# Seventeen loop orders for the half-size products and eight for the row tiles of a two-layer mixer trunk

**Profile.** How to read it: one execution, slowest core, us unless ns; L and a number is a source line. 1 busy time by engine, 2 the same in 40 slices (tenths; PEclk the granted TensorE clock), 3 DMA queues, 4 the chain that set the end, 5 groups by cost and what they waited for, 6 DMA issues and landing times.

```text
span 2281.8 us, 40576 instructions
## 1 busy us (share of the span) xinstructions
PE 2259.0 (99%) x16971; PEld 2238.0 (98%) x16971; DVE 1383.9 (61%) x1486; ACT 869.9 (38%) x1366; POOL 905.1 (40%) x603
## 2 busy tenths in 40 slices
PE   7999999999999999999999999999999999999998
PEld 7999999999999999999999999999999999999998
DVE  6776777556663565643476776774566636566334
ACT  6433333344444444322233333334334444333133
POOL 3555665566555300000047556654665551000000
PEclk9999999999999999999999999999999999999999
DMA  8322122234333565554452222223343326656444
GB/s 299 89 66 71 53 76 66 76 126 134 121 111 114 202 221 189 188 166 125 135 173 76 66 62 61 66 66 117 125 134 115 101 92 237 224 198 200 125 153 135
DMA packets 260519, 294.06 MB, mean 129 GB/s; under 512 B 9032, under 2 KB 218224, under 8 KB 260336
## 3 DMA queue, kind: packets, MB, share of 16 engines
q1 hardware_dynamic: 260176, 291.40, 39.4%
q10 hardware_dynamic: 160, 0.05, 0.0%
HBM read 206.84 MB, written 84.57 MB: 128 GB/s over the span
## 4 chain that ended last, share of the span: by engine, by line
PE 92%; issue 2%; DVE 2%; ACT 1%; POOL 1%; DMA 1%; SPq 1%; DVEq 0%; ACTq 0%; POOLq 0%
PE ps L1609 61%; PE ps L1651 21%; PE ps L1872 3%; DVE t_lo L1147 1%; PE ps L1660 1%; PE ps L1659 1%; PE ps L1658 1%; PE ps L1755 1%; PE ps L1700 1%; PE ps L1689 1%; DMA xs<-x_keep 1%; POOL s_lo L693 1%; PE ps L1598 0%; SPq L519 0%; DVE t_raw L1137 0%
## 5 line engine op out<-in xcount | busy, mean ns | idle before, releaser
L1609 PE MATMUL ps<-t_lo,s_hi 128*128 128x288 f32 x3808 | 783.7, 287 | 0.0
L1609 PE MATMUL ps<-t_hi,s_lo 128*128 128x288 f32 x3808 | 780.4, 286 | 0.0
L1609 PE MATMUL ps<-t_hi,s_hi 128*128 128x288 f32 x3808 | 775.5, 285 | 0.7 <-ACT snap L840 0.7
L1609 PEld LDWEIGHTS ps<-t_hi,s_hi 128*128 128x128 f32 x3808 | 581.3, 188 | 1.1 <-issue 1.0
L1609 PEld LDWEIGHTS ps<-t_hi,s_lo 128*128 128x128 f32 x3808 | 581.7, 188 | 0.0
L1609 PEld LDWEIGHTS ps<-t_lo,s_hi 128*128 128x128 f32 x3808 | 579.7, 188 | 0.0
L1180 DVE TENSOR_TENSOR e<-ps,snap 128x544 f32<-128x544 f32 x272 | 195.6, 722 | 498.1 <-PE ps L1609 379.0
L693 POOL TENSOR_TENSOR s_lo<-w_pair,s_hi 128x512 fp32r<-128x512 f32 x136 | 231.7, 1704 | 319.2 <-ACT s_hi L830 319.2
L840 ACT ACTIVATE snap<-ps 128x544 f32<-128x544 f32 x272 | 169.1, 622 | 420.3 <-PE ps L1609 419.9
L830 ACT ACTIVATE s_hi<-w_pair 128x512 fp32r<-128x512 f32 x204 | 127.4, 627 | 161.0 <-PE ps L1609 160.9
L704 POOL TENSOR_TENSOR sA<-w_pair 128x512 f32<-128x512 f32 x68 | 89.3, 1314 | 211.8 <-DVE s_lo L1168 211.8
(11 more groups left out here) (242 smaller groups left out, 3715.5 us busy)
## 6 DMA issues: line engine op xcount, KB each, us to landing
w_pair<-in_w_in_dram SPq DMA_DIRECT2D x136, 512.0 KB, 5.1
w_raw<-in_w_o_dram SPq DMA_DIRECT2D x24, 512.0 KB, 5.3
xs<-x_keep SPq DMA_DIRECT2D x16, 544.0 KB, 6.1
prod_keep<-e SPq DMA_DIRECT2D x16, 544.0 KB, 2.7
v_keep<-e SPq DMA_DIRECT2D x16, 544.0 KB, 6.2
z_keep<-e SPq DMA_DIRECT2D x16, 544.0 KB, 3.8
prod_raw<-prod_keep SPq DMA_DIRECT2D x16, 544.0 KB, 6.7
vT<-v_keep SPq DMA_DIRECT2D x16, 544.0 KB, 7.4
```

What stands on the lines that cost most here:

```text
L1609: i = mm(region(r)[:, at_:at_ + n], s[j][:, k, :], b[operand][:, k, at_:at_ + n], start=(FRESH[j] and k == 0 and t == 0), stop=(k == 3 and ...
```

**Timings so far.**

- time, median of 3 runs: 2283.59 us (2282.77 to 2284.52)
- profiled execution: its own time, and its span: 2283.67 us, 2281.8 us
- TensorE busy: 2259.0 us, 99%
- VectorE, ScalarE, GpSimd busy: 61%, 38%, 40%
- matmuls, and weight loads: 16,971 each
- mean granted TensorE clock: 0.998 of full speed
- matmuls of line 1609 (half-size products): 11,424

**Computes.**

```python
h = rmsnorm(x, g)
p = h @ w_in                      # 1024 x 9216, split into ten parts
u = c * hc                        # gated short convolution
a = ((b * conv3(u)) * silu(z_a)) @ w_a
o, s_new = retention(rotary(q), rotary(k), v, s_prev)   # 4 heads, by chunks
r = (head_norm(o) * silu(z_r)) @ w_r
x = x + (sigmoid(g_a) * a + sigmoid(g_r) * r) @ w_o
```

**Change tried.** Two functions give the order of the loops. `product_order(n)` returns the 24 triples (`k`, `t`, `p`) of a product by the pair's number modulo 17, so that each of 17 orders serves two pairs of each layer. `row_order(m)` returns the nine pairs of term and column block of a row tile by the output tile's number. The flags that begin and end an accumulation follow the order, and the wait for the low parts stands ahead of the first matmul that reads them.

```diff
+def product_order(n):
+    v = n % 17
+    ks, ts, ps_ = range(4), (0, 1, 2), (0, 1)
+    if v < 6:
+        terms = ((0, 1, 2), (0, 2, 1), (1, 0, 2), (2, 0, 1), (1, 2, 0), (2, 1, 0))[v]
+        return [(k, t, p) for k in ks for t in terms for p in ps_]
+    if v == 6:
+        return [(k, t, p) for k in ks for t in ts for p in (1, 0)]
+    if v == 7:
+        return [(k, t, (p + t + k) % 2) for k in ks for t in ts for p in ps_]
+    if v < 11:
+        return [(k, t, p) for k in ks for p in ps_ for t in ((0, 1, 2), (0, 2, 1), (1, 0, 2))[v - 8]]
+    if v < 13:
+        return [(k, t, p) for p in ps_ for k in ks for t in ((0, 1, 2), (0, 2, 1))[v - 11]]
+    if v < 15:
+        return [(k, t, p) for k in ((0, 2, 1, 3), (3, 2, 1, 0))[v - 13] for t in ts for p in ps_]
+    if v == 15:
+        return [(k, t, p) for k in ks for t in ((0, 1, 2), (2, 1, 0))[k % 2] for p in ps_]
+    return [(k, t, p) for two in ((0, 1), (2, 3)) for t in ts for k in two for p in ps_]
+
+def row_order(m):
+    terms, cols = range(3), range(3)
+    if m < 4:
+        return [(t, c) for t in ((0, 1, 2), (0, 2, 1), (1, 0, 2), (2, 0, 1))[m] for c in cols]
+    if m < 6:
+        return [(t, c) for c in cols for t in ((0, 1, 2), (0, 2, 1))[m - 4]]
+    if m == 6:
+        return [(t, c) for t in terms for c in (2, 1, 0)]
+    return [(t, c) for t in terms for c in ((0, 1, 2), (2, 1, 0))[t % 2]]
...
             def product(l, n, j):
-                for k in range(4):
-                    for t, (s, b) in enumerate(((s_hi, t_hi), (s_hi, t_lo), (s_lo, t_hi))):
-                        for at_, n in ((0, WIDE), (WIDE, HALF - WIDE)):
-                            i = mm(region(r)[:, at_:at_ + n], s[j][:, k, :], b[operand][:, k, at_:at_ + n],
-                                   start=(FRESH[j] and k == 0 and t == 0), stop=(k == 3 and t == 2),
-                                   skip_group_check=True)
+                begun, left = set(), [12, 12]
+                for k, t, p in product_order(n):
+                    s, b = ((s_hi, t_hi), (s_hi, t_lo), (s_lo, t_hi))[t]
+                    at_, cols = ((0, WIDE), (WIDE, HALF - WIDE))[p]
+                    left[p] -= 1
+                    i = mm(region(r)[:, at_:at_ + cols], s[j][:, k, :], b[operand][:, k, at_:at_ + cols],
+                           start=(FRESH[j] and p not in begun), stop=(left[p] == 0), skip_group_check=True)
+                    begun.add(p)
...
             def row_tile(u, slot_, k, tiles, split, count):
-                for t, (w, b) in enumerate(((w_hi, hi), (w_lo, hi), (w_hi, lo))):
-                    if t == 2:
+                begun, left, split_there = set(), [3, 3, 3], False
+                for t, c in row_order((u - U_A) % NU % KT):
+                    w, b = ((w_hi, hi), (w_lo, hi), (w_hi, lo))[t]
+                    if t == 2 and not split_there:
                         pe.wait_ge(split, count)
-                    for c, cn in enumerate((THIRD, THIRD, LAST)):
-                        i = mm(ps[:, 3 * slot_ + c, 0:cn], w[u % 2][:, k * P:(k + 1) * P], b[:, c * THIRD:c * THIRD + cn],
-                               start=(k == 0 and t == 0), stop=(k == KT - 1 and t == 2))
+                        split_there = True
+                    cn = (THIRD, THIRD, LAST)[c]
+                    left[c] -= 1
+                    i = mm(ps[:, 3 * slot_ + c, 0:cn], w[u % 2][:, k * P:(k + 1) * P], b[:, c * THIRD:c * THIRD + cn],
+                           start=(k == 0 and c not in begun), stop=(k == KT - 1 and left[c] == 0))
+                    begun.add(c)
```

**Estimate beforehand.** The prediction took TensorE to bound the kernel end to end, with only matmul pace or a new wait able to move it. New waits, term order and kept banks at nothing summed to zero to a few us: 2285 us, range 2276 to 2296.

**Outcome.** New time over old: 1.0036, so close to no change.

The changed kernel takes 2291.45 us (median of 5 runs, 2291.06 to 2291.70); the kernel before took 2282.77 us beside it (2282.59 to 2284.52). The ratio is 1.0036, with a 95% interval of 1.0024 to 1.0048: slower by 8.7 us. The profiled execution took 2291.7 us, its span is 2289.9 us.

A forecast was written before the change was run, and what follows sets the result against it.

The forecast's parts named there:

- likeliest case: Whole kernel: time within 0.2% of the kernel before, put at 2285 us; chance 0.63, against faster 0.13 and slower 0.24.
- TensorE bounds the kernel, and only its pace or a new wait can move the end.: Whole kernel: the last-ending chain is 92% TensorE, 61% of the span in the products, 21% in the row tiles.
- New waits cost nothing.: Row tiles with m above 0 reach the low parts' wait sooner, but m = 0 read them before; priced at nothing.
- The order of the terms is free.: Products: each term starts 0.25 us later whether the next keeps or changes its weights, so term order should cost nothing.
- A kept bank costs nothing that I can see, and the sum is zero to a few us.: Orders 7 to 12 and some 560 row-tile matmuls: 256 columns start every 0.12 us, staying in a bank or crossing.
- 0.247 us for two matmuls: Products: a term's two column blocks, in two banks; about 10 ns per matmul above the columns at 2.4 GHz.
- The way to the slower side: Products and row tiles: staying in a bank costs 3 ns over about 3,500 matmuls, 10 us, 2294 us; slower 0.24.
- The 3 ns between 0.120 and 0.117 us: 256-column matmuls: 0.120 us in a one-bank run against about 0.117 in the products, taken as the price of staying.

**Why the prediction was right in its range and wrong in its likeliest case.**

The forecast was 2285 us, likeliest no change, with a range of 2276 to 2296. The kernel became slower, 2291.45 us, which had a chance of 0.24.

The main cause, shown alone for two of the orders and argued for the rest: nine of the 17 product orders read the moving columns from SBUF in a sequence of addresses at which TensorE takes 10 to 50 ns more for 24 matmuls, 2983 to 3023 ns in place of 2973. Over the 252 products of these orders, of 476 in all, that is 8.7 us. With those nine orders put back and everything else of the change left in, the kernel took 2283.09 us against 2283.12 before; with one of the dearest orders, the one that puts two blocks of the contraction inside the terms, for all pairs, 2304.75 us. Its banks and matmul widths alternate as in the kernel before. With that order's weights, but the old moving columns, a product took 2973 ns; with the old weights and that order's moving columns, 3020 ns. A sequence of addresses that runs like that of blocks 0, 2, 1, 3 gave, with the old weights and banks, the two times of that order. The order with the second column block first alternates banks and widths too, only the other way round. For the other six, which run two or more matmuls of one column block in succession and make up 5.9 us, the address is the cause by argument: they also change the sequence of banks, which cost nothing where it was tried by itself (256 columns), and the sequence of widths, which was not tried by itself.

Point by point:

- *TensorE bounds the kernel, and only its pace or a new wait can move the end.* Right. TensorE is 93% of the chain after the change, the products' wait for other engines is 0.7 us before and after, and the whole loss lies in the steps between matmuls.
- *New waits cost nothing.* Right: the row tiles take the third term earlier in some orders, and their steps sum to 487.1 us after against 487.4 before.
- *The order of the terms is free.* Right: the five new orders that only permute terms took the old 2973 ns, whether successive matmuls kept their weights or not. The Trainium skill, page "SBUF — State Buffer", section "Who interferes with whom", gives TensorE two independent read ports, one for the moving operand and one for weights; the trace agrees as far as one and the same weights for all 24 matmuls changed nothing, 2973 ns.
- *A kept bank costs nothing that I can see, and the sum is zero to a few us.* The first half is right as far as it was tried by itself; the step to the sum failed: it holds no term for the sequence of the moving addresses, which cost 8.7 us. With all matmuls 256 columns wide, a product took 2853 ns with the banks alternating and 2853 with twelve in a row, and with the moving columns in another sequence 2847 and 2847. But from "banks are free, terms are free" I concluded that the pace is free. Each loop order also changes which columns are read after which, and I took 0.247 us for two matmuls as a constant of the engine. It is a mean. The steps from start to start in the kernel before run from 125 to 135 ns for 288 columns and from 113 to 120 ns for 256, in a pattern that repeats every two blocks of the contraction. The rows of two matmuls in the trace of before step by 0.24, 0.25 or 0.26 us (below); I read that as rounding. A block lies 2176 bytes after its neighbour, 8.5 times 256, which fits a pattern of two blocks.
- *The way to the slower side: 3 ns for each matmul that stays in a bank, 10 us in all, 2294 us.* Near in size by chance, wrong in its cause; that the range, whose slower side this price sets, holds the measured time is luck to that extent. The order with the second column block first, the one with blocks 0, 2, 1, 3 and the one with two blocks inside the terms never stay in a bank, and cost 27, 27 and 47 ns a product in the mean. The 3 ns between 0.120 and 0.117 us for 256 columns lies within what addresses alone do: 256 columns from one start took 116.7 to 120.0 ns a matmul (2800 to 2880 ns for 24), with the banks unchanged. On the matmuls that gave the 0.120 us, whose moving columns begin at multiples of 1024 bytes from their tiles' starts, it was not tried.

The rows of the kernel before, inside a product:

```profile
699.79 0.41 PE L1609 MATMUL ps<-t_hi,s_lo 128*128 128x288 f32 x2
700.05 0.41 PE L1609 MATMUL ps<-t_hi,s_hi 128*128 128x288 f32 x2
700.30 0.41 PE L1609 MATMUL ps<-t_lo,s_hi 128*128 128x288 f32 x2
700.54 0.41 PE L1609 MATMUL ps<-t_hi,s_lo 128*128 128x288 f32 x2
```

What stays open is the rule by which the addresses set the pace. A period of 256 bytes agrees with the constant starts (0 and 64 columns alike, 2880 ns), and the order with two blocks inside the terms, with its blocks dealt so that its addresses run like those of blocks 0, 2, 1, 3, took that order's times (2983 and 3023 ns by turns). But blocks 0, 1, 3, 2, for which the same rule gave these times, took 2993 and 3014, and block 0 alone took 2960 ns and blocks 0 and 2 together 3000, though they differ by a multiple of 256 bytes.

**What to carry to other kernels.**

Where TensorE is never idle, the loop order and the layout of the moving operand are a cost of their own, up to 1.7% of a product here between orders with equal matmuls, weights and waits (2973 to 3023 ns); read it from starts to starts, summed over a whole loop body and not from one or two steps. When a loop order is judged, list what it changes in weights, moving addresses and banks, and price each; an order that is dear at one width or start can be the cheaper one at another. Where a block of the moving operand begins within 256 bytes is worth trying out: starting it 8 columns later took 2.8% off matmuls of 256 columns here (2880 to 2800 ns for 24), which was not tried in a whole kernel that computes the reference.

**What the runs showed of the hardware that was not expected.**

- The pace is exact and repeats: in both layers, and in pairs 17 apart, a product of one order takes the same time within 1 ns, apart from the first one or two after a change of order and those in which TensorE waited. These carry something of what ran before (3012 and 2985 ns, then 2973). The order with blocks 0, 2, 1, 3 alternates between 2983 and 3023 ns from product to product through all its pairs.
- A matmul of 256 columns takes 116.7 to 120.0 ns from start to start, by the start of its moving columns, where 256 columns at 2.4 GHz are 106.7 ns; the granted clock was 1.00 of full speed in these stretches. The Trainium skill, page "TensorE: Matmul & The Clock Gate", section "Back-to-back issue gap", gives columns divided by 2.4 plus about 2.5 ns for an isolated matmul, an estimate of 109.2 ns here, and warns that real streams differ; these runs are 7.5 to 10.8 ns above it.
- The row tiles, whose column blocks all begin at multiples of 256 bytes from the tile's start, took 1500 to 1502 ns for nine matmuls (the median) with any order of terms, and with three matmuls in succession into one bank or one into each; with the three column blocks in reverse they took 1509 ns.
